# Two joint 512-column products, a new ScalarE order, and the up slab's remainder on GpSimd in a fused decoder trunk

### What does this kernel compute?

```python
def swiglu(x, w_gate, w_up, w_down):        # D_MODEL 1024, FFN_DIM 2816 = 22 x 128
    return (jax.nn.silu(x @ w_gate) * (x @ w_up)) @ w_down
...
x = layer_norm(DN_ALPHA * x + 0.5 * swiglu(x, ffn1_w_gate[i], ffn1_w_up[i], ffn1_w_down[i]),
               ln_g[i, 0], ln_b[i, 0])
```

### What does the change do?

`x_hi` and `x_lo` become the two halves of one tensor. `prod3` and `prod5` multiply the `hi` weights once with both halves in one matmul of 2 x 256 columns, hi·hi landing in the left half of bank A and hi·lo in the right; the lo·hi matmuls stay at 256 columns. ScalarE then copies the right half, and VectorE adds the left half to it (`join3`, `join_last`). The up slab's remainder `up_rest` goes from VectorE to GpSimd. ScalarE's and VectorE's lists inside the groups get a new order. At the start a few semaphores are merged (left out below).

```diff
-        x_hi = sb("x_hi", [P, KC, SEQ], F32R)
-        x_lo = sb("x_lo", [P, KC, SEQ], F32R)
+        x = sb("x", [P, 2, KC, SEQ], F32R)
+        x_hi, x_lo = x[:, 0], x[:, 1]
...
+            def up_rest(g):
+                hi, rest = w_up(g)
+                pool.wait_ge(up_hi, g.count + 1)
+                pool.wait_ge(late_lo, g.count + 1)
+                pool.tensor_tensor(rest, raw_half(g.up, 1), hi.bitcast(F32), ALU.subtract).then_inc(up_lo, 1)
...
                 for part in range(len(FPARTS)):
+                    for g in st.groups[part][1:]:
+                        up_rest(g)
                     feed(st.out[part][-1])
...
                 def keep3(g):
                     act.wait_ge(m5, g.count + 1)
-                    act.activation(snaps(g, 2), bank_a(g)[:, 0:256], ACT.Copy).then_inc(snap3, 1)
+                    act.activation(snaps(g, 2), bank_a(g)[:, 256:512], ACT.Copy).then_inc(snap3, 1)
...
-                def silu_second(g):
+                def right_last(g):
                     act.wait_ge(m3, g.count + 1)
                     act.wait_ge(z["hidden"], st.p0 + g.pair - 1)
-                    act.activation(gated[g.pair % 2][:, half[1]], bank_a(g)[:, 0:256], ACT.Silu).then_inc(z["gated"], 1)
+                    act.activation(gated[g.pair % 2][:, half[1]], bank_a(g)[:, 256:512], ACT.Copy).then_inc(last_right, 1)
+
+                def silu_second(g):
+                    act.wait_ge(last_out, g.count + 1)
+                    own = gated[g.pair % 2][:, half[1]]
+                    act.activation(own, own, ACT.Silu).then_inc(z["gated"], 1)
...
                     for g in mine:
-                        if before and before is not begin:
-                            keep3(before)
                         if g is not begin:
                             keep1(g)
                         if g.next:
                             gate_round(g.next)
                         if before:
+                            right_last(before)
+                        if g.next:
+                            pair_round(g.next, 0)
+                        if before:
                             silu_second(before)
                         keep2(g)
                         if g.next:
-                            pair_round(g.next, 0)
-                            if g is begin:
-                                keep3(g)
                             pair_round(g.next, 1)
+                            up_round(g.next)
                         else:
                             feed(st.out[part][0])
                         if before:
                             hi(before.pair, before.first)
+                        if g.next:
+                            keep3(g)
                         silu_first(g)
-                        if g.next:
-                            up_round(g.next)
                         before = g
                     feed(st.out[part][1])
                     keep3(before)
+                    right_last(before)
                     silu_second(before)
...
                 def up2(g):
-                    dve.wait_ge(snap3, g.count + 1)
+                    dve.wait_ge(joined3, g.count + 1)
                     dve.wait_ge(m7, g.count + 1)
...
+                def join3(g):
+                    dve.wait_ge(snap3, g.count + 1)
+                    dve.tensor_tensor(snaps(g, 2), snaps(g, 2), bank_a(g)[:, 0:256], ALU.add).then_inc(joined3, 1)
+
+                def join_last(g):
+                    own = gated[g.pair % 2][:, half[1]]
+                    dve.wait_ge(last_right, g.count + 1)
+                    dve.tensor_tensor(own, own, bank_a(g)[:, 0:256], ALU.add).then_inc(last_out, 1)
...
                     for g in mine:
-                        if before:
-                            up2(before)
                         if g.i == 1:
                             first(g)
                         if g.next:
                             sums_first(g.next)
                         if g.i != 1 and g is not begin:
                             first(g)
                         if g.next:
                             sums_second(g.next)
+                        if before:
+                            join_last(before)
+                        if g.next:
                             if g is not begin:
                                 gate_rest(g.next)
                             pair_rest(g.next)
-                        if before:
-                            up1(before)
                         if g.next:
                             late_rest(g.next)
                         if before:
+                            up1(before)
+                        join3(g)
+                        up2(g)
+                        if before:
                             lo(before.pair, before.first)
-                        if g.next:
-                            up_rest(g.next)
                         before = g
-                    up2(before)
+                    join_last(before)
                     up1(before)
...
+            def quarter_joint(g, w, i, both, begin, rest, done):
+                hi, lo = w
+                a = bank_a(g)[:].rearrange("p (h s) -> p h s", h=2)
+                columns = [slice(512 * i + P * k, 512 * i + P * k + P) for k in range(4)]
+                for k, c in enumerate(columns):
+                    pe.matmul(a, hi[:, c], both[:, :, k, :], start=begin and k == 0, stop=False, skip_group_check=True)
+                pe.wait_ge(*rest)
+                for k, c in enumerate(columns):
+                    last = pe.matmul(a[:, 0, :], lo[:, c], both[:, 0, k, :], start=False, stop=k == 3, skip_group_check=True)
+                last.then_inc(done, 1)
...
                 def prod3(g):
-                    pe.wait_ge(snap3, g.count + 1)
+                    pe.wait_ge(joined3, g.count + 1)
                     pe.wait_ge(pair_hi, 2 * g.count + 2)
-                    quarter(bank_a(g)[:, 0:256], w_pair(g, 1), 1, x_block(1, 1), False, (late_lo, g.count + 1), m3)
+                    quarter_joint(g, w_pair(g, 1), 1, x[:, :, 4:8, half[1]], False, (late_lo, g.count + 1), m3)
...
-                    quarter(bank_a(g)[:, 0:256], w_pair(g, 1), 0, comb[1], False, (late_lo, g.count + 1), m5)
+                    quarter_joint(g, w_pair(g, 1), 0, x[:, :, 0:4, half[1]], False, (late_lo, g.count + 1), m5)
```

More of the change, by code:

```diff
@@ L374, in build @@
                 4: (t4[0], t4[1])}
+        rows_joint = ra[:, 0:2048].rearrange("p (h k s) -> p h k s", h=2, k=4)
         lng = sb("lng", [P, NLN, KC])
@@ L411, in build @@
         pool_set = sem("pool_set")
-        iota_done = sem("iota_done")
         dist_f = sem("dist_f")
@@ L418, in build @@
         cmp_in = sem("cmp_in")
-        sinks_neg = sem("sinks_neg")
         out_done = sem("out_done")
@@ L457, in build @@
         snap1, snap2, snap3 = [sem(f"snap{i}") for i in range(1, 4)]
-        first_out, up2_out, up1_out = sem("first_out"), sem("up2_out"), sem("up1_out")
+        first_out, last_right, last_out, up_out = sem("first_out"), sem("last_right"), sem("last_out"), sem("up_out")
+        joined3 = sem("joined3")
         diff_ready, comb_hi, comb_lo = sem("diff_ready"), sem("comb_hi"), sem("comb_lo")
@@ L634, in _ @@
             pool.memset(eps[:], EPS).then_inc(pool_set, 1)
-            pool.iota(dist_i[:, 0:512], [[1, 512]], base=-384, channel_multiplier=-1).then_inc(iota_done, 1)
+            pool.iota(dist_i[:, 0:512], [[1, 512]], base=-384, channel_multiplier=-1).then_inc(pool_set, 1)
             pool.iota(dist_i[:, 512:640].rearrange("p (i n) -> p i n", i=NT), [[-128, NT], [16, 32]], base=0,
-                      channel_multiplier=-1).then_inc(iota_done, 1)
-            pool.iota(dist_i[:, 640:896], [[1, 256]], base=-128, channel_multiplier=-1).then_inc(iota_done, 1)
-            pool.wait_ge(pool_set, 5)
+                      channel_multiplier=-1).then_inc(pool_set, 1)
+            pool.iota(dist_i[:, 640:896], [[1, 256]], base=-128, channel_multiplier=-1).then_inc(pool_set, 1)
+            pool.wait_ge(pool_set, 8)
             pool.affine_select(out=ident[:], in_=ident[:], compare_op=ALU.not_equal, fill=1.0, base=0,
@@ L655, in masks @@
                 pool.wait_ge(consts_in, 64)
-                pool.tensor_scalar(nsinks[:], sinks[:], -1.0, None, ALU.mult).then_inc(sinks_neg, 1)
+                pool.tensor_scalar(nsinks[:], sinks[:], -1.0, None, ALU.mult).then_inc(dist_ready, 1)
             def base(st, j):
@@ L710, in mixer @@
                     pool.wait_ge(x_ready, KC * (st.ln + 1))
-                    pool.wait_ge(sinks_neg, 1)
+                    pool.wait_ge(dist_ready, 6)
                     for p in range(2):
@@ L1250, in _ @@
         def _(dve):
-            dve.wait_ge(iota_done, 3)
+            dve.wait_ge(pool_set, 8)
             dve.tensor_copy(dist[:, 0:512], dist_i[:, 0:512]).then_inc(dist_f, 1)
@@ L1487, in up2 @@
                 def up2(g):
-                    dve.wait_ge(snap3, g.count + 1)
```

(15 more changed lines are left out.)

### What does the profiler show before the change?

One profiled execution on the slowest core, in us unless ns is written; L12 is line 12 of the kernel. 1 busy time (PEld: TensorE's weight loads), 2 busy tenths in 40 slices (PEclk: granted clock), 3 DMA queues, 4 the chain that ended last, 5 costly groups with the idle time before them and its releaser, 6 DMA issues.

```text
span 2184.3 us, 35402 instructions
## 1 busy us (share of the span) xinstructions
PE 2161.4 (99%) x13640; PEld 1918.4 (88%) x13640; DVE 1334.5 (61%) x2315; ACT 1068.6 (49%) x1927; POOL 779.0 (36%) x573
## 2 busy tenths in 40 slices
PE   9999999999999999999999999999999999999998
PEld 8999998878888989898899999887778887989896
DVE  7656667464436928385766666657655346747475
ACT  4434345563435525254643534466654445535353
POOL 3201116567638030305420111555548555120203
PEclk9999999999999999999999999999999999999999
DMA  4323334213313333333232333320004312333332
GB/s 152 122 93 95 110 113 134 77 49 109 123 39 107 107 97 108 95 110 123 87 118 96 97 107 114 119 79 29 20 11 132 110 49 77 116 97 96 108 97 78
DMA packets 58199, 207.50 MB, mean 95 GB/s; under 512 B 6960, under 2 KB 7088, under 8 KB 57264
## 3 DMA queue, kind: packets, MB, share of 16 engines
q1 hardware_dynamic: 56016, 197.68, 28.9%
q10 hardware_dynamic: 2016, 7.55, 0.9%
HBM read 203.10 MB, written 2.10 MB: 94 GB/s over the span
## 4 chain that ended last, share of the span: by engine, by line
PE 93%; DVE 3%; ACT 1%; POOL 1%; issue 1%; DMA 0%; DVEq 0%; ACTq 0%
PE bank L1772 14%; PE bank L1773 14%; PE bank L1774 14%; PE bank L1983 11%; PE bank L1988 11%; PE bank L1985 11%; PE bank L2184 2%; PE bank L2145 2%; PE bank L2117 1%; PE bank L2118 1%; PE bank L1872 1%; PE bank L1874 1%; PE bank L1873 1%; PE bank L1791 1%; PE bank L1802 1%
## 5 line engine op out<-in xcount | busy, mean ns | idle before, releaser
L627 POOL TENSOR_TENSOR w_lo<-w_raw,w_hi 128x1024 fp32r<-128x1024 f32 (+1 forms) x226 | 530.1, 2354 | 1175.3 <-ACT w_hi L804 1175.2
L1772 PE MATMUL bank<-h_hi,w_hi 128*128 128x512 f32 x960 | 377.8, 394 | 1.5 <-DVE h_lo L1751 0.8
L1773 PE MATMUL bank<-h_lo,w_hi 128*128 128x512 f32 x960 | 374.4, 390 | 0.0
L1774 PE MATMUL bank<-h_hi,w_lo 128*128 128x512 f32 x960 | 373.8, 389 | 0.0
L804 ACT ACTIVATE w_hi<-w_raw 128x1024 fp32r<-128x1024 f32 (+1 forms) x227 | 230.4, 1021 | 130.5 <-PE bank L1774 92.4
L1772 PEld LDWEIGHTS bank<-h_hi,w_hi 128*128 128x128 f32 x960 | 180.3, 188 | 45.5 <-issue 3.3
L1774 PEld LDWEIGHTS bank<-h_hi,w_lo 128*128 128x128 f32 x960 | 180.2, 188 | 38.2
L1773 PEld LDWEIGHTS bank<-h_lo,w_hi 128*128 128x128 f32 x960 | 180.5, 188 | 34.2
L1983 PE MATMUL bank<-x_hi,w_hi 128*128 128x256 f32 x864 | 139.6, 284 | 0.3
L1772 PE MATMUL bank<-x_hi,w_hi 128*128 128x512 f32 x352 | 139.2, 396 | 0.0
L1988 PE MATMUL bank<-x_hi,w_lo 128*128 128x256 f32 x864 | 138.9, 283 | 0.0
(11 more groups left out here) (307 smaller groups left out, 5036.0 us busy)
## 6 DMA issues: line engine op xcount, KB each, us to landing
w_raw<-w_dram SPq DMA_DIRECT2D x315, 512.0 KB, 3.5
w_raw<-w_dram SPq DMA_DIRECT2D x64, 448.0 KB, 3.3
f<-mem_dram ACTq DMA_DIRECT2D x5, 1024.0 KB, 5.2
out_dram<-t SPq DMA_DIRECT2D x8, 256.0 KB, 2.2
t<-x_dram SPq DMA_DIRECT2D x2, 512.0 KB, 6.9
f<-cmp_w_dram ACTq DMA_DIRECT2D x1, 1024.0 KB, 4.9
t<-x_dram ACTq DMA_DIRECT2D x2, 256.0 KB, 5.5
t<-x_dram ACTq DMA_DIRECT2D x1, 512.0 KB, 8.1
```

Source lines behind the costliest of these rows:

```text
L627: pool.tensor_tensor(w_lo[:, slot(s), 0:n * P], w_raw[:, s % RAW, 0:n * P], w_hi[:, slot(s), 0:n * P].bitcast(F32), ALU.subtract).then_inc ...
L1772: pe.matmul(dst, w_hi[:, slot(s), w], m_hi[:, k, :], start=k == 0, stop=False)
L1773: pe.matmul(dst, w_hi[:, slot(s), w], m_lo[:, k, :], start=False, stop=False)
L1774: last = pe.matmul(dst, w_lo[:, slot(s), w], m_hi[:, k, :], start=False, stop=k == n - 1)
```

### How fast was the old version?

| what | value |
|---|---|
| time, median of 3 runs | 2187.02 us (2186.76 to 2187.73) |
| span of the profiled execution | 2184.3 us |
| PE busy | 2161.4 us (99%) |
| VectorE (DVE) busy | 1334.5 us (61%) |
| ScalarE (ACT) busy | 1068.6 us (49%) |
| GpSimd (POOL) busy | 779.0 us (36%) |
| PE's share of the chain that ended last | 93% |
| granted TensorE clock, mean | 0.999 of full speed |
| GpSimd remainder of a whole 128x1024 slab (L627) | 2354 ns each |

### What was expected?

The prediction took TensorE, busy all 10.08 us of a group, as the bound. From 2187.0 us it took off 8.1 us for the joint matmuls, with nothing added for waits, giving 2178.9; it predicted 2179.5 us, range 2176.5 to 2187.

### Faster or slower?

The kernel now needs 0.62% more time.

| | before | after |
|---|---|---|
| median | 2186.89 us (4 runs) | 2200.47 us (4 runs) |
| span of the profiled execution | 2184.3 us | 2199.4 us |
| PE busy | 2161.4 us | 2161.7 us |
| VectorE / ScalarE / GpSimd busy | 1334.5 / 1068.6 / 779.0 us | 1368.4 / 1099.5 / 862.8 us |
| granted clock, mean | 0.999 | 0.993 |

The change made the kernel slower: the ratio of the time after to the time before is 1.0062, with a 95% interval of 1.0048 to 1.0076.

What follows compares the result with a forecast made beforehand.

Steps and rivals of the forecast that it cites:

- Neither should stop TensorE: Groups of the four feed-forwards: neither the joined sum nor GpSimd's remainder should make TensorE wait; no time added to 2178.9 us.
- the joined sum of the two halves: Between prod5 and prod3: about one copy and one addition, under 1 us, while prod1 and prod2 run 2.88 us.
- GpSimd's remainder: In the groups: GpSimd is idle there and can take the up slab's remainder without stopping TensorE.
- The check that was made: Joined sum under 1 us against 2.88 us of prod1 and prod2; VectorE about 9.05 us of a 9.97 us group.
- VectorE's 8.88 us become about 9.05: VectorE per group: loses a 0.68 us subtraction, gains two additions at 0.42 us, stays within TensorE's 9.97 us.
- The saving in TensorE's stream: Joint products: 0.0133 us less per pair, 608 pairs over 76 groups, 8.1 us; a group shrinks from 10.08 to about 9.97.
- The counter-case: VectorE stretched from 9.05 to 10.25 us becomes the bound; 0.17 us more per group, about 2200 us; slower by over 0.2%: 0.11.

### Why was the prediction wrong?

The prediction was 2179.5 us, from a saving of 8.1 us in TensorE's stream and no new wait; the kernel took 2200.47 us against 2186.89 before.

**The main cause.** The new order on ScalarE makes TensorE wait once in each of the four feed-forwards, for 15.3 us in all, and lose 1.6 to 2.6 us more each time to the lower clock behind the wait, 9.2 us in all. In the first group ScalarE rounds the next group's weight sums before it copies the sum of `prod6`, one of the group's seven products, out of PSUM. At that point VectorE is behind with its work and the sums are late. The copy that the next product, `prod5`, needs runs at 51.65 us, where it ran at 46.95 us with the copy put first, although its input is ready, and TensorE waits 3.8 us. With the copy put first again in these four groups, and nothing else changed, the kernel took 2188.31 us, 12 us less. With only this copy moved back in the kernel before, it took 2207.12 us, about 22 us more. Both directions were run, so this cause is shown. The Trainium skill, PSUM — Partial Sum Buffer, section Engine vs sequencer instructions, says that ScalarE's, VectorE's and GpSimd's queues are strict FIFO. The trace agrees: the copy started at 51.65 us, right after the rounding that started at 50.69, and at 46.95 us where it stood ahead of it.

**The step that failed: "Neither should stop TensorE", and a sum without a wait behind it.** The prediction asked that no other engine fall behind, and weighed two things for it: the joined sum of the two halves, and GpSimd's remainder. ScalarE's new order stood in the sum at nothing, without a reason; the four waits and the clock behind them cost 24.5 us there. The check that was made, of the time between two products and of VectorE's load, is one of a steady group, well behind a feed-forward's first, where it holds: no such wait shows there. It left out the first group, where VectorE comes from another list: the remainders of the first group's gate and up weights stand right ahead of the sums, back to back from 47.03 us on. The rows that it read all came from later groups. The trace of the kernel before had the answer: ScalarE's rounding waited 3.38 us for VectorE's sum in that group, and the copy stood ahead of the wait. The joined sum, too, stops TensorE in a first group once the copy no longer does: with the copy put first, the product that needs it waited 1.94 us.

**What the wait cost besides itself** was not foreseen. Behind the idle 3.8 us the granted clock was 0.51, the level of 1.2 GHz, for 5.2 us in the first feed-forward, and work of about 2.84 us took that long. With dummy matmuls in the wait the clock stayed at 1.00 and the kernel took 2192.42 us, 8 us less, with `prod5` starting no earlier. The Trainium skill, Advanced Engine Details and Errata, section Clock Domains, says that TensorE's clock is gated to 1.2 GHz when idle. The trace agrees with the level, 0.51 of full speed.

**"VectorE's 8.88 us become about 9.05"** was the sum of its operations, and it left out a wait that the new order makes. VectorE's addition of the two halves waits 0.97 us in a steady group for a copy that ScalarE makes only after rounding VectorE's own product. VectorE's turn was 10.12 us, a little over TensorE's 9.99. That cost TensorE only about 0.1 us, in the last group of a part of seven, but there was no margin: with the remainder put back on VectorE its turn was 10.72 us and the kernel took 2224.68 us. In the new order the moved remainder was thus needed, and GpSimd's piece of the change wasn't the one that lost.

**The saving in TensorE's stream was right in kind, a little large in size.** 0.0133 us for each of 608 joint matmuls made 8.1 us. A steady group went from 10.08 to 9.99 us, about 0.095 us by two groups (172.22 - 152.25 = 19.97), which over 76 groups would be 7.2 us. A whole part of seven groups went from 67.67 to 67.20 us, 0.47 us, which is less than seven times 0.095. And with the joint matmuls split again, and the first groups mended, the kernel took 2193.44 instead of 2187.42 us, 6.0 us.

**The sum.** From its first product to its first down product, the first part of a feed-forward took 48.21, 48.24, 48.22 and 48.56 us before and 53.38, 52.73, 53.74 and 53.68 us after, 20.3 us more in all. In these stand the four waits, 15.3 us, and the four slow stretches, 9.2 us; what is taken off is a part of the saving, and small gaps that the kernel before had there (33 quarter products of 1.44 us are 47.5). The other eight parts took 67.67 us before and 67.19 to 67.22 after, 3.7 us less in all. Together that is 16.6 us, and the spans differ by 15.1. Most of the rest lies ahead of the first part, which began at 43.48 us before and 42.41 after. The traces of the other runs have that start anywhere from 41.90 to 43.65 us, the latest with the change's own start of the kernel, so it is not put down to the change.

**The counter-case**, VectorE stretched to 10.25 us a group and a time of 2200 us, named the time by luck: its way was another, as the steady groups got shorter and VectorE's turn was 10.12 us.

What stays open: with the copies and the addition of the first group early, the kernel took 2187.42 us, not the 2176 that is left when the waits and the slow stretches are taken off 2200.5. That 2176 was too low, as the time before less the 6.0 us of saving is about 2181. Waits of 1.1 and 0.7 us, for ScalarE's copy and VectorE's hidden product, stay in the second and third groups of each feed-forward, 6.9 us in all, which is about the rest. One addition of VectorE in each feed-forward took 1.40 to 1.42 us beside GpSimd there instead of 0.68. How much of these waits is VectorE's new order and how much is GpSimd was not tested, and whether an order exists that keeps the whole saving was not tried.

### What carries over to other kernels?

An order that is right in the steady state of a loop must be checked in its first turn too, where another engine arrives with a backlog. In an engine's list, an operation that the bottleneck waits for belongs ahead of one that waits for a late producer. And a short wait of TensorE is priced with what the clock may take behind it: here 3.8 us of waiting cost about 6.

### What did the runs show of the hardware?

- The clock fell during or behind each of the four waits of 3.8 us (granted 0.51 to 0.52 behind them). In the run with only the first copy put ahead, TensorE waited 1.94 to 1.98 us four times, and the clock fell behind two of these waits and stayed at 1.00 behind the other two. The table by windows (as above: core; window; busy time of PE, PEld, DVE, ACT, POOL; granted clock; DMA) over one of the waits with a fall and over the stretch behind it:

```profile
52.60:54.55 1.95, 0.02 (x1) 0.00 (x0) 1.92 (x4) 1.95 (x6) 0.23 (x1) 1.00 0.65 252
55.80:59.20 3.40, 3.40 (x19) 3.40 (x18) 3.37 (x6) 2.05 (x4) 0.00 (x0) 0.51 0.52 159
```

  Around waits of 1.1 and 0.7 us, with the first group's copies and addition early, it stayed at 1.00 in all four feed-forwards.
- GpSimd's subtraction of 128x512 took 1.296 us, against 0.68 us for the same on VectorE. VectorE's operations on PSUM beside it kept their durations (0.42 us for an addition of 128x256). An addition of VectorE with only SBUF operands that came to lie beside it took 1.40 to 1.42 us instead of 0.684, once in each feed-forward, in the kernel with the first group's copies and addition early, and 0.96 us where it lay beside only the end of it (first feed-forward, with the first copy alone put ahead). In the changed kernel no operation of that line took over 0.69. The place that the change gives the subtraction, beside PSUM work, thus matters here.
